# Held input tiles, weights in runs, and six re-placed waits in a two-layer mixer kernel

## The diff under test

1. At the start, tiles of x from the eighth on (t = 7) are issued only when V's weights have landed; the input weights lie in DRAM so that each block is one run of each partition.
2. In layer 1, V's tiles take banks 0 and 2 to 7, and the transposes TR of tiles 8 to 15 all take bank 1.
3. In attention, an item with a TE, and the one that comes two later, do their background work after the weighted sum of the next item.
4. DVE's drain of the last TE stands before pooling's first unit.
5. Two weight loads at the end of each half of the merge stand before the last add to X's lower half.
6. ScalarE's small Exp ahead of attention is done in layer 1 too, and the last output tile is written in two halves by two queues.

```diff
@@ -45,15 +45,18 @@
 
 
 
+
 FIRST_QK = [(0, 0), (0, 4), (0, 1), (0, 5)]
 LATER_QK = [(h, u) for h in range(4) for u in (0, 4, 1, 5, 2, 6, 3, 7) if (h, u) not in FIRST_QK]
 BLOCK_END = [g for g, (h, qb, kt, r) in enumerate(ITEMS) if r == 3]
 BACKGROUND = [[] for _ in ITEMS]
 _halves = [("QK", h, u, k0) for h, u in LATER_QK for k0 in (0, 4)]
+LATE = set()
 _turns = [(_g + (13, 11, 9, 9)[_n % 4], ("TE", _n // 4, _n % 4, 0)) for _n, _g in enumerate(BLOCK_END[:-1])]
 for _g in range(0, len(ITEMS), 2):
     if _turns and _turns[0][0] <= _g + 1 and (not _halves or _halves[0][3] == 0):
         BACKGROUND[_g].append(_turns.pop(0)[1])
+        LATE.update((_g, _g + 2))
     elif _halves:
         BACKGROUND[_g].append(_halves.pop(0))
 
@@ -101,7 +104,7 @@
         return nc.dram_tensor(name, shape, F32, kind="ExternalInput").ap()
 
     M.x_d = din("x", [T, D])
-    M.w_in_d = din("w_in_p", [L, 128, 8, 4608])
+    M.w_in_d = din("w_in_p", [L, 128, 8 * 4608])
     M.w_c_d = din("w_c", [L, 8, 128, SLOT])
     M.w_out_d = din("w_out_p", [L, 128, 8, 1024])
     M.pool_w_d = din("pool_w_p", [L, 128, 4, 128])
@@ -280,7 +283,7 @@
             if t == 0:
                 held["V"] = k8(weights(l, "V"), 512)
             wait_drained(("TR", l, t))
-            proj_tm(held["V"], t, ("V", l, t), t % 6)
+            proj_tm(held["V"], t, ("V", l, t), t % 6 if l == 0 else (0, 2, 3, 4, 5, 6, 7)[t % 7])
 
         def ga_block(tb):
             if tb == 0:
@@ -304,7 +307,7 @@
             for t in range(NT):
                 v_tile(t)
                 if 1 <= t <= 8:
-                    tr(l, t + 7, 6 + t % 2)
+                    tr(l, t + 7, 1)
             for tb in range(4):
                 ga_block(tb)
         last_use[(l, "V")] = ("V", l, 15)
@@ -386,17 +389,23 @@
         pe.wait_ge(S.mask, 32)
         scores(0)
         scores(1)
-        for g in range(len(ITEMS)):
-
-            if g % 2 == 0 and g + 2 < len(ITEMS):
-                scores(g + 2)
-                scores(g + 3)
+        def background(g):
             for kind, h, n, k0 in BACKGROUND[g]:
                 if kind == "QK":
                     qk_unit(h, n, 7, k0, k0 + 4)
                 else:
                     te_unit(h, n)
+
+        for g in range(len(ITEMS)):
+
+            if g % 2 == 0 and g + 2 < len(ITEMS):
+                scores(g + 2)
+                scores(g + 3)
+            if g not in LATE:
+                background(g)
             weighted(g)
+            if g - 1 in LATE:
+                background(g - 1)
 
 
         Wp = k8(weights(l, "PIN"), 512)
@@ -577,9 +586,9 @@
                 tr_out(l, t)
         for tb in range(4):
             ga_block(tb)
-        if l == 0:
-            act.wait_ge(S.lam, 4)
-            act.activation(out=M.ST[:, 4:8], in_=M.ST[:, 0:4], func=AF.Exp).then_inc(S.lam_exp, 1)
+
+        act.wait_ge(S.lam, 4 if l == 0 else 7)
+        act.activation(out=M.ST[:, 4:8], in_=M.ST[:, 0:4], func=AF.Exp).then_inc(S.lam_exp, 1)
         for g, (h, qb, kt, r) in enumerate(ITEMS):
 
             c0 = 128 * max(r, 0)
@@ -679,6 +688,8 @@
             if hf == 1 and l + 1 < L:
                 x_squares(l + 1, 14)
                 x_squares(l + 1, 15)
+    act.wait_ge(S.xp, 16 * L)
+    act.dma_start(out=M.y_d[T - 128:T, 0:512], in_=M.X[:, NT - 1, 0:512]).then_inc(S.out, 16)
 
 
 def dve_program(nc, M, S, B):
@@ -816,15 +827,21 @@
         for tb in range(4):
             wait_drained(("GA", l, 3, tb))
         dve.wait_ge(S.lam, 7)
-        for g in range(len(COMBINE)):
-            for kind, h, n, k0 in BACKGROUND[g] if g < len(ITEMS) else ():
+        def background_out(g):
+            for kind, h, n, k0 in BACKGROUND[g]:
                 if kind == "TE":
                     te_out(h, n)
                 elif k0 == 4:
                     qk_out(h, n)
+
+        for g in range(len(COMBINE)):
+            if g < len(ITEMS) and g not in LATE:
+                background_out(g)
             if g < len(ITEMS) and ITEMS[g][3] > 0:
                 h, qb, kt, r = ITEMS[g]
                 o_out(4 * h + qb, r + 3)
+            if g - 1 in LATE:
+                background_out(g - 1)
             for n, part in COMBINE[g]:
                 combine(n, part)
 
@@ -832,6 +849,7 @@
         dve.memset(M.PIN[:, :, 0:16], 0.0)
         dve.memset(M.WA[:, 0:16], 0.0)
         step(dve.memset(M.WB[:, 0:16], 0.0))
+        te_out(3, 3)
         dve.wait_ge(S.rcnt, 16)
         for ui, (g, hp) in enumerate(POOL_UNITS):
             h0 = 16 * hp
@@ -862,8 +880,6 @@
                 stepped()
                 ins = dve.tensor_tensor(out=M.PL[:, 0, 0:16], in0=M.T16[:], in1=P[:, 16:32], op=ALU.subtract)
             ins.then_inc(S.pl, 1)
-            if ui == 0:
-                te_out(3, 3)
 
 
         dve.wait_ge(S.sw, 16 * (l + 1))
@@ -973,8 +989,8 @@
             pool.wait_ge(S.full[b], n)
         if kind in WIN_OFF:
             c0, n = WIN_OFF[kind]
-            out = slot[:, 0:8 * n].rearrange("p (k n) -> p k n", k=8)
-            src = M.w_in_d[l, :, :, c0:c0 + n]
+            out = slot[:, 0:8 * n]
+            src = M.w_in_d[l, :, 8 * c0:8 * (c0 + n)]
         elif kind.startswith("C"):
             out = slot
             src = M.w_c_d[l, int(kind.split("_")[1])]
@@ -1090,14 +1106,16 @@
                 if tl > 0:
                     add_lower(l, t - 1)
                 out_rstd(l, t)
+                if tl == 7:
+
+                    load()
+                    load()
                 if hf == 1 and l + 1 < L and tl >= 2:
                     x_rstd(l + 1, t - 2)
             add_lower(l, hf * 8 + 7)
-            load()
             if hf == 1 and l + 1 < L:
                 x_rstd(l + 1, 14)
                 x_rstd(l + 1, 15)
-            load()
 
 
 def sp_program(nc, M, S, B):
@@ -1112,6 +1130,8 @@
         if t == 5:
 
             sp.wait_ge(S.x[2], 16)
+        elif t == 7:
+            sp.wait_ge(S.ring[0], 16)
         sp.dma_start(out=M.X[:, t, :], in_=M.x_d[t * 128:(t + 1) * 128, :]).then_inc(S.x[t], 16)
 
     sp.wait_ge(S.xs, NT)
@@ -1132,10 +1152,15 @@
             sp.wait_ge(S.xd, 16 * (l + 1))
             sp.dma_start(out=M.POSTG[:], in_=M.post_g_d[:, l + 1, :]).then_inc(S.postg, 16)
     for t in range(NT):
-        sp.wait_ge(S.xp, 16 * (L - 1) + t + 1)
+        if t < NT - 1:
+            sp.wait_ge(S.xp, 16 * (L - 1) + t + 1)
         sp.wait_ge(S.xd, 16 * (L - 1) + t + 1)
-        sp.dma_start(out=M.y_d[t * 128:(t + 1) * 128, :], in_=M.X[:, t, :]).then_inc(S.out, 16)
-    sp.wait_ge(S.out, 16 * NT)
+        if t < NT - 1:
+            sp.dma_start(out=M.y_d[t * 128:(t + 1) * 128, :], in_=M.X[:, t, :]).then_inc(S.out, 16)
+        else:
+
+            sp.dma_start(out=M.y_d[t * 128:(t + 1) * 128, 512:1024], in_=M.X[:, t, 512:1024]).then_inc(S.out, 16)
+    sp.wait_ge(S.out, 16 * (NT + 1))
 
 
 def _prep_weights(inp):
@@ -1147,7 +1172,10 @@
     cols += list(range(2560, 3072)) + list(range(2048, 2560)) + list(range(4096, 4608)) + \
         list(range(3072, 3584)) + list(range(3584, 4096))
     cols = np.array(cols)
-    w_in_p = np.ascontiguousarray(w_in[:, :, cols].reshape(L, 8, 128, 4608).transpose(0, 2, 1, 3))
+    w_in_k = w_in[:, :, cols].reshape(L, 8, 128, 4608).transpose(0, 2, 1, 3)
+
+    w_in_p = np.concatenate([w_in_k[:, :, :, c0:c0 + n].reshape(L, 128, 8 * n) for c0, n in
+                             sorted(WIN_OFF.values())], axis=2)
     w_merge = np.asarray(inp["w_merge"], f)
     w_branch = np.asarray(inp["w_branch"], f)
     wm = w_merge.reshape(L, 8, 128, 3, 8, 128)
```

## The program it belongs to

```python
h = rms_norm(x, pre_g)
q, k, v, g_a, p_in, g_b, s_u, s_v, g_c = split(h @ w_in)      # w_in: 1024 x 4608
y_a = rms_norm(o, subln_g) * (1 - lam_init)                  # o: differential attention, 4 heads, chunk-causal
y_b = multi_scale_pool(p_in, pool_w, pool_b, pool_scale)     # trailing means over 2, 4, 8, 16 frames
y_c = spatial_gating(s_u, s_v, ...)                          # blocks of 128 positions
ys = stack([y_a, y_b, y_c]) * silu(stack([g_a, g_b, g_c]))
branch = einsum('bsnw,nwd->bsnd', ys, w_branch)
gates = sigmoid(h @ w_merge + b_merge)
merged = sum(gates * branch, over the three branches)
x = x + rms_norm(merged @ w_out, post_g)
```

## The kernel as it stood

| what | value |
|---|---|
| time, median of 3 (lowest to highest) | 1480.56 us (1480.13 to 1481.42) |
| the profiled execution: its time, its span | 1481.32 us, 1480.3 us |
| spans of the 8 cores | 1468.4 to 1480.3 us |
| PE busy | 1372.2 us, 93% |
| DVE, ACT, POOL busy | 48%, 44%, 33% |
| mean granted TensorE clock of the cores | 0.990 to 0.995 |
| first 70 us: the queue with x (q1) | 9.20 MB, 40.0% of the 16 DMA engines |
| first 70 us: the queue with the weights (q0) | 2.95 MB, 31.6% |
| boundary of the layers: POOL's power for a reciprocal root, its last | 1.41 us |
| boundary: POOL's add to the lower half of X | 1.26 us |
| GpSimd's issue of one weight load | 0.94 us |
| pooling, layer 0: eight matmuls after the wait; eight at full pace | 2.97 us; 1.73 us |

### Profiler output for the unedited kernel

How to read it: one execution, slowest core, us unless ns; L and a number is a source line. 1 busy time by engine, 2 the same in 40 slices (tenths; PEclk the granted TensorE clock), 3 DMA queues, 4 the chain that set the end, 5 groups by cost and what they waited for, 6 DMA issues and landing times.

```text
span 1480.3 us, 25677 instructions; the slowest of 8 cores (1468.4 to 1480.3 us)
## 1 busy us (share of the span) xinstructions
PE 1372.2 (93%) x8580; PEld 694.6 (47%) x8736; DVE 717.6 (48%) x1089; ACT 654.4 (44%) x919; POOL 484.7 (33%) x554
## 2 busy tenths in 40 slices
PE   2999888899999999999989889888999999999997
PEld 1545555544444444444444555554444444444443
DVE  2616765684832225433471465667776322252225
ACT  3647676745332222333442576665543322222222
POOL 2301101134553335434550101111464433453335
PEclk9999999999999999999999999999999999999999
DMA  9511101104125343544341111102033243455442
GB/s 258 102 15 16 29 3 30 30 22 58 33 37 100 71 63 60 96 87 71 58 65 15 16 16 30 30 4 48 1 58 65 39 91 65 75 163 93 91 64 115
DMA packets 43423, 88.06 MB, mean 59 GB/s; under 512 B 2464, under 2 KB 33696, under 8 KB 39200
## 3 DMA queue, kind: packets, MB, share of 16 engines
q0 software_dynamic: 36816, 65.62, 27.1%
q1 hardware_dynamic: 6336, 20.25, 3.9%
q10 hardware_dynamic: 144, 0.52, 0.2%
HBM read 143.62 MB, written 8.39 MB: 103 GB/s over the span
## 4 chain that ended last, share of the span: by engine, by line
PE 76%; DVE 7%; issue 6%; POOL 4%; DMA 3%; ACT 2%; DVEq 0%; POOLq 0%; ACTq 0%
PE PS L480 21%; PE PS L250 17%; PE PS L498 10%; PE PS L257 7%; PE PS L322 7%; PE PS L376 6%; PE PS L356 3%; DMA RING<-w_in_p 2%; PE PS L516 2%; ACT PTB L587 2%; DMA RING<-w_c 2%; DVE OT L946 2%; POOL X L1004 1%; POOL ST L992 1%; POOL ST L989 1%
## 5 line engine op out<-in xcount | busy, mean ns | idle before, releaser
L480 PE MATMUL PS<-HT,RING 128*128 128x512 bf16 x1505 | 341.0, 380 | 7.0 <-DMA RING<-w_c 5.4
L587 ACT ACTIVATE PTB<-PS 128x1024 bf16<-128x1024 f32 (+1 forms) x320 | 267.5, 894 | 112.9 <-PE PS L356 71.7
L928 DVE TENSOR_TENSOR M<-PS,GT 128x512 f32<-128x512 f32 x192 | 132.5, 691 | 330.9 <-PE PS L498 233.4
L250 PE MATMUL PS<-HT,RING 128*128 128x512 bf16 x1251 | 282.7, 380 | 5.8 <-DVE YA L776 4.2
L659 ACT ACTIVATE GT<-PS,VPP 128x512 bf16<-128x512 f32 x192 | 131.4, 687 | 325.2 <-PE PS L480 325.1
L480 PEld LDWEIGHTS PS<-HT,RING 128*128 128x128 bf16 x1536 | 150.1, 98 | 185.3 <-issue 7.3
L250 PEld LDWEIGHTS PS<-HT,RING 128*128 128x128 bf16 x1280 | 124.0, 98 | 149.2 <-issue 6.8
L1075 POOL TENSOR_TENSOR M<-M 128x512 f32<-128x512 f32 x64 | 80.8, 1262 | 250.0 <-DVE M L928 250.0
L376 PE MATMUL PS<-VA,PTB 128*128 128x130 bf16 x2176 | 151.4, 222 | 0.3 <-DVE OS L783 0.3
L376 PEld LDWEIGHTS PS<-VA,PTB 128*128 128x128 bf16 x2176 | 135.5, 99 | 31.0 <-issue 4.4
L322 PE MATMUL PS<-HT,RING 128*128 128x512 bf16 x456 | 119.6, 382 | 16.2 <-DVE YA L776 9.3
(11 more groups left out here) (100 smaller groups left out, 1507.3 us busy)
## 6 DMA issues: line engine op xcount, KB each, us to landing
RING<-w_c POOLq DMA_DIRECT2D x32, 1152.0 KB, 9.4
RING<-w_in_p POOLq DMA_DIRECT2D x14, 1024.0 KB, 9.7
X<-x SPq DMA_DIRECT2D x16, 512.0 KB, 14.1
RING<-w_out_p POOLq DMA_DIRECT2D x8, 1024.0 KB, 9.1
y<-X SPq DMA_DIRECT2D x16, 512.0 KB, 2.8
RING<-w_in_p POOLq DMA_DIRECT2D x8, 512.0 KB, 5.8
POSTG<-post_g_rep SPq DMA_DIRECT2D x2, 512.0 KB, 8.0
PREG<-pre_g_rep ACTq DMA_DIRECT2D x1, 512.0 KB, 6.2
```

Of the source, the lines that this page charges most:

```text
L250: ins = pe.matmul(out=PS[:, b, :], lhsT=W[:, k, col0:col0 + 128], rhs=HT[:, k, tb * 512:(tb + 1) * 512], start=(k == 0), stop=(k == 7))
L480: ins = pe.matmul(out=PS[:, b, :], lhsT=W[:, (n * 8 + k) * 128:(n * 8 + k + 1) * 128], rhs=HT[:, k, tb * 512:(tb + 1) * 512], start=(k == ...
L587: drain(act.activation(out=M.PTB[:, g % 4, :, c0:512], in_=PS[:, b - 1:b + 1, c0:512], func=AF.Exp, scale=0.125), b)
L928: drain(dve.tensor_tensor(out=(M.M0, M.M1, M.M1)[n][:], in0=PS[:, b, :], in1=M.GT[:, n, :], op=ALU.mult), b)
```

## Forecast, written ahead of the run

The prediction took TensorE (PE) to bound the kernel nearly everywhere, so removed PE idle time counts as gain. Its terms summed to minus 26.5 us, thus 1454, taken as 1455 us, range 1445 to 1467.

## On the chip

Faster: a run takes 0.97% less time than it did.

The changed kernel takes 1466.32 us (median; 1466.01 to 1466.87) against 1480.74 us for the kernel before: 14.4 us less, a ratio of 0.9903 with a 95% interval of 0.9886 to 0.9920. The profiled execution spans 1465.0 us on its slowest core, core 6. The spans of the eight cores are 1458.9 to 1465.0 us, where they were 1468.4 to 1480.3, and the mean clock granted to TensorE (PE) on them is 0.993 to 0.995 of the full 2.4 GHz. PE is busy for 1374.4 us (94%); DVE, ACT and POOL for 49%, 45% and 33%. DMA packets fell from 43423 to 23855 for the same 88.06 MB.

What follows compares the result with a forecast made beforehand.

Steps and rivals of the forecast that it cites:

- Start: At the kernel's start, PE waits for V's weights; four or five x tiles fewer go ahead of them: minus 7 us.
- Attention: In attention, waits for ONB and QK's drain nearly go, of 26.6 us in all; exponentials give part back: minus 13 us.
- Pooling: At pooling, the 4.2 us wait for YA and some slow matmuls go; the first pooled tile comes later: minus 4 us.
- Merge: In the merge, two waits for C weights, 5.4 us, shrink as the loads come about 2.2 us earlier: minus 4 us.
- Boundary: At layer 1's V, WO's 5.2 us drain wait goes, but the shared bank stalls PE later and longer: plus 3 us.
- The early Exp and the halved store: Early Exp in layer 1 and the halved last store at the end: minus 1.5 us together.

## Looking back

### Why the prediction was right or wrong

The forecast was 1455 us, 26.5 us less by its sum; 14.4 us came, within the range and in the right direction, with about half of the size. The largest single cause of the measured gain is the layout of V's weights at the start: laid out in runs they land 16.7 us after their issue instead of 27.9, the gate's projection begins 5.9 us earlier on average (64.0 to 58.1 us), and that part alone took the kernel to 0.9955 of its time (6.7 us). The main cause of the shortfall is attention: of the 13 us forecast for it, its late placing alone brought 2.5.

- **Start, minus 7 forecast, because fewer x tiles go ahead of the weights.** The size was near (5.8 us on average over the cores), the step was wrong, and the size is luck: the forecast gave the layout in runs no term. Holding x back alone brought 4.0 us, the runs alone 5.9, both together 5.8. Between 10 and 16 us the weights' queue and x's queue move one packet for one (359 and 359 before, 98 and 95 with the runs), and with the longer packets the weights get 0.77 MB through instead of 0.36. So the weights were there before the eighth tile of x was due, and the hold had nothing to hold. What PE waits for there is now x's third tile, which lands at 19.0 us.
- **Attention, minus 13 forecast from 26.6 us of waits.** This step failed: with the late placing alone the kernel took 0.9983 of its time, 2.5 us less, and at full clock a layer's attention fell by 1.4 us (194.6 to 193.2). Pairs of items with a transpose became 0.26 to 0.35 us shorter in most cases and the next pair 0.15 to 0.26 longer in most, because PE then stood before an exponential or before DVE's copies of the sums. With the exponentials halved both without and with the late placing, it was worth 3.0 to 3.6 us a layer instead of 1.4, which shows that ScalarE took about 2 us of a layer back. The forecast did name the exponentials, but let half of the 26.6 us be kept where 2.5 to 2.8 us were. It expected the waits for the transpose's drain (9.3 us) to stay; they went too, and were no more of a gain than the others. With halved exponentials 3.6 us of them stood in the late placing again.
- **Pooling, minus 4 forecast.** The wait of 2.13 us for the drain went, but PE waited 1.02 us for the first pooled tile and 0.72 us for the second: DVE's adds, four of 1.2 to 2.0 us in a unit, set the pace there. The stage took 62.4 us before and 62.2 to 62.3 after on core 6. The slow matmuls behind the wait (2.97 us for eight on core 4) that the forecast wanted to win back were on cores 4 and 5 in layer 0 and on core 0 in layer 1; on core 6 eight took 1.89 us. With the late placing alone they came on five cores in layer 0 and four in layer 1, and in the full change on none. So moving the drain seems to keep away a loss of 1.7 us on such cores, which would make it worth more than the two stages tell; no run has the drain's move alone.
- **Merge, minus 4 forecast.** The mechanism was right, the size off: minus 1.3 and minus 1.4 on core 6, minus 0.8 and 1.5 on average. In layer 0 the wait for C's weights was 1.2 us there and went; in layer 1, 3.4 us became 2.3, where the forecast took 2.2 off.
- **Boundary, plus 3 forecast.** Right, and smaller: plus 1.8 on core 6 (39.5 to 41.3 us), plus 2.2 on average. The wait grew from 5.2 to 7.2 us for the reason forecast, and with the two banks put back the stage was 38.8 us on average instead of 41.0 and the kernel 1462.67 us.
- **The early Exp and the halved store, minus 1.5 forecast.** Minus 1.3 in the first pair of layer 1 (5.62 to 4.35 us on core 4) and minus 0.5 at the end (9.7 to 9.2). On cores 1, 3, 5 and 7 the kernel before had a stretch at half clock there as well, and the changed one has none.

With 5.8, 2.5, 0, 2.7, -1.8 and 1.8 us these terms give 11.0. The rest lies mostly in the clock, which the forecast left out but for the matmuls behind pooling's wait. The mean granted clock of the eight cores was 0.9924 before and 0.9939 after, 2.2 us of PE's time over the span. Away from the start, the boundary and the end, the cores spent 85.0 us in all at 1.2 GHz before and 23.8 after, in attention, pooling and the merge; a busy PE loses half of that, 3.8 us less on each core. At the boundary the time at 1.2 GHz grew from 51.0 to 68.0 us in all. Core 6 lost the stretches in both attentions, and there the stages fell by 2.5 and 3.6 us, more than the placing and the Exp explain. That a given stretch went because a given wait went is argued from where they lie, not shown by a run.

The Exp can be seen in two lines of ACT. Before, core 4:

```profile
822.32 1.28 ACT L587 ACT_TABLE_LOAD   x1 [6.65 <-PE PS L362]
```

and after, core 6:

```profile
807.87 0.20 ACT L591 ACTIVATE ST<-ST 128x4 f32<-128x4 f32 x1
...
813.23 2.21 ACT L596 ACTIVATE PTB<-PS 128x1024 bf16<-128x1024 f32 x3 [5.15 <-PE PS L365]
```

The small Exp takes the load of the table with it into time in which ScalarE idles. The Trainium skill ("ScalarE: Activation LUTs", section "What ACT_TABLE_LOAD costs") states about 1283 ns for one; the trace agrees with 1.28 us.

### What to carry to other kernels

A sum of waits is not a gain: compare the time of a whole period (here a pair of items) with what each other engine needs for it, and count no more than the distance to the next engine's pace. When two transfers share the DMA engines, look at the size of their packets before their order; a layout that makes the urgent one's packets larger can do more than holding the other back, and makes the hold idle. A bank that is reused at once ties PE to the slowest thing in front of its drain, so at a stage's seam two banks in turn are worth more than an early free one.

### What the hardware showed beyond that

Two queues with work moved the same number of packets, whatever their size. V's block is the same 2 MB in DRAM in both layouts, and its queue's share of DMA time in the first 18 us rose from 28.3% to 38.2% with longer packets as the only change. Idle PE of 7.2 us at the boundary, and of 5.2 us with the two banks put back, was followed by matmuls at half pace (eight in 3.41 us, at 1.2 GHz). The same program shows such stretches on some cores and not on others, at the same places of the work: in layer 0's attention cores 0, 2, 6 and 7 of the kernel before had one at 162 to 164 us, core 3 had one at 271 us, and cores 1, 4 and 5 had none.
